# Expert weights laid out by long runs per partition, with strided reads on TensorE to match

## The chip, the cores and the metric

The kernel runs on one NeuronCore of one Trainium2 chip. The metric is the device time of one execution in microseconds. The kernel before was timed three times: 1833.4 us in the median, 1829.88 and 1841.77 us at the ends.

## The reference, cut to what matters

One inference step of a two-layer decoder trunk for 512 prompt tokens and 32 sample tokens, all in float32, D = 1024. Each of the two layers has an attention part and then a mixture of experts; only the experts bear on this change. A router gives each token two of 32 experts. Each expert is a gated MLP with a first ("up") matrix of 1024 x 512 and a second ("down") matrix of 256 x 1024:

```python
for g in range(N_GROUPS):
    up = jnp.einsum('td,edf->tef', t, w_up[g])
    gate, val = jnp.split(up, 2, axis=-1)
    hid = jax.nn.silu(gate) * val * comb[:, g, :, None]
    out = out + jnp.einsum('tef,efd->td', hid, w_down[g])
```

The sums run over d (1024 terms) in the first product and over f (256 terms) in the second. The order in which the terms of a sum are grouped is free: any assignment of d to a partition and a step is right, as long as both operands of the product use the same one.

## The kernel before, in words

The program is written by hand, engine by engine, and every engine follows its own fixed order; semaphores tie them together. After the routing of a layer, each expert owns 64 slots, and two experts make a pair of 128 slots. There are 16 pairs per layer.

One pair goes like this. GpSimd gathers the 128 token rows of the pair into `xg` (slots on the partitions, 1024 features along the row) by an indirect DMA (L539). TensorE turns `xg` into `xgT` with eight 128x128 transposes (`turn_rows`, L831 to L836); in a transpose the data is the stationary operand, loaded into the array, and the identity is the moving one. ScalarE copies the result out of PSUM (`turn_copy`, L1366). Then for each of the two experts TensorE computes the up product (L855): for 4 blocks of 128 of the 512 outputs, and for 8 steps k over the 1024 features, the stationary operand is a 128x128 block of `WU[b]` and the moving operand are the 64 columns of `xgT[:, k]`. Each of these float32 products appears in the trace as two weight loads and two matmuls. ScalarE takes the SiLU (L1382), VectorE multiplies gate and value into `hid` (L1848), and the down product (L867) has `hid` as its stationary operand and 512 columns of `WD[b]` as its moving one. ScalarE scales the result (L1388) and writes it to DRAM (L1392).

The order on TensorE inside the loop is: up products of the pair (L855), transposes of the next pair (L835), down products of the pair (L867). Two pairs are unrolled (q = 0 and 1), and each has its own two weight buffers, so `WU` and `WD` have four buffers. The queue of SyncE loads an expert's weights (L444 and L446 in `expert`) into a buffer as soon as TensorE has finished the down product of the expert that used it (`down_done`), in all 32 experts per layer, 3 MB each. TensorE waits for both of an expert's loads (`exp_in`) before its up product.

In the weights' layout before, feature d = 128 k + p lies on partition p at step k. So a partition's piece of the up matrix is eight separate runs of 512 floats (2 KB), and of the down matrix two runs of 1024 floats (4 KB). Both stationary operands, `xg[:, 128 kk : 128 kk + 128]` and `WU[b][:, k, 128 f : 128 f + 128]`, are read as 128 neighbouring floats per partition. A third set of code (`more`, L875 to L892) serves experts with more than 64 tokens.

Of the kernel before, what the change touches and what calls it, by code (L numbers as in the profile page):

```python
# [23 lines left out]
P = 128  # L24
D = 1024
KD = D // P
# [19 lines left out]
SLOTS = 64  # L46
# [74 lines left out]
def build(nc, x_prompt, x_sample, mem_prompt, state_ret, cache_fox_k, cache_fox_v, cache_fox_logf, cache_mem_k,  # L121
# [7 lines left out]
    def S(name):  # L129
        if name not in sems:  # L130
            sems[name] = ctx.enter_context(nc.semaphore(name))
        return sems[name]

    with ctx:
# [31 lines left out]
        def view(t, at, *shape, rows=(0, P)):  # L166
            n = int(np.prod(shape))
            v = t[rows[0]:rows[1], at:at + n]
            if len(shape) == 2:
                v = v.rearrange("p (a b) -> p a b", a=shape[0])  # L170
            elif len(shape) == 3:
                v = v.rearrange("p (a b c) -> p a b c", a=shape[0], b=shape[1])
            return v
# [5 lines left out]
        def bank(b, lo=0, hi=512, rows=(0, P)):  # L179
            return ps[rows[0]:rows[1], b * 512 + lo:b * 512 + hi]  # L180
# [6 lines left out]
        ident = C("ident")  # L187
# [108 lines left out]
        WU = [view(big, 0, KD, 512), view(big, 4096, KD, 512), view(ring, 0, KD, 512), view(ring, 4096, KD, 512)]  # L296
        WD = [view(big, 8192, 2, D), view(big, 8192 + 2048, 2, D), view(mix_t, 0, 2, D), view(mix_t, 2048, 2, D)]

        xg, yb = view(work, 0, D), view(work, D, D)
        xgT = view(work, 2 * D, KD, P)  # L300
        sg = view(work, 3 * D, 2, P)
        hid = view(work, 3 * D + 256, 2, 2, SLOTS)
        sgx = view(work, 3 * D + 512, 2, P)
# [76 lines left out]
        def _(sp):  # L380
# [55 lines left out]
            def mem_values(l):  # L436
                sp.wait_ge(S("tok_done"), l + 1)
                for b in range(DB):
                    sp.dma_start(mvc[:, b], cache_mem_v[l, b].rearrange("(t p) h d -> p t (h d)", p=P)) \
                        .then_inc(S("mv_in"), 16)  # L440

            def expert(l, e, b):

                sp.dma_start(WU[b], w_up[l].rearrange("g e (k p) f -> p (g e) k f", p=P)[:, bass.ds(e, 1)]  # L444
                             .rearrange("p a k f -> p (a k) f")).then_inc(S(f"exp_in{b}"), 16)
                sp.dma_start(WD[b], w_down[l].rearrange("g e (k p) f -> p (g e) k f", p=P)[:, bass.ds(e, 1)]  # L446
                             .rearrange("p a k f -> p (a k) f")).then_inc(S(f"exp_in{b}"), 16)

            def experts(l):

                sp.wait_ge(S("wo_mm"), 10 * (l + 1))
                for b in range(2):
                    expert(l, b, b)
                sp.wait_ge(S("rt_mm"), NT * (l + 1))
                for b in range(2, 4):
                    expert(l, b, b)
                ln_params(2 * l + 1)
                with sp.Fori(1, NE // 4) as r:
                    for b in range(4):
                        sp.wait_ge(S("down_done"), r * 4 + (NE * l + b - 3))  # L460
                        expert(l, r * 4 + b, b)
                sp.wait_ge(S("lists"), l + 1)
                more = sp.value_load(lists[0:1, 16:17], min_val=0, max_val=MORE)
                with sp.If(more > 0):
                    with sp.Fori(0, more) as x:
                        sp.wait_ge(S(f"more_step{l}"), x * 9 + 1)
                        e = sp.value_load(lists[0:1, bass.ds(x, 1)], min_val=0, max_val=NE - 1)
                        sp.dma_start(WU[0], w_up[l].rearrange("g e (k p) f -> p (g e) k f", p=P)
                                     [:, bass.ds(e, 1)].rearrange("p a k f -> p (a k) f")) \
                            .then_inc(S(f"more_w{l}"), 16)  # L470
                        sp.dma_start(WD[0], w_down[l].rearrange("g e (k p) f -> p (g e) k f", p=P)
                                     [:, bass.ds(e, 1)].rearrange("p a k f -> p (a k) f")) \
                            .then_inc(S(f"more_w{l}"), 16)
                sp.wait_ge(S("down_done"), NE * (l + 1))


# [168 lines left out]
        def _(pe):  # L645
            mm, tr = nc.tensor.matmul, nc.tensor.transpose
# [184 lines left out]
            def turn_rows():  # L831
                for half in range(2):
                    for k in range(4):
                        kk = 4 * half + k
                        last = tr(bank(2 + half, P * k, P * k + P), xg[:, kk * P:kk * P + P], ident)  # L835
                return last  # L836

            def experts(l):

                s = l * PAIRS  # L840
                g = l * (PAIRS + 1)
                if l == 0:
                    pe.sem_inc(S("xg_free"), 1)
                pe.wait_ge(S("slots"), l + 1)
                pe.wait_ge(S("xg_in"), 16 * (g + 1))
                turn_rows().then_inc(S("xg_free"), 1)
                with pe.Fori(0, PAIRS // 2) as r:
                    for q in range(2):
                        pe.wait_ge(S("xgt"), r * 2 + (g + q + 1))
                        for j in range(2):  # L850
                            b = 2 * q + j
                            pe.wait_ge(S(f"exp_in{b}"), r * 32 + (16 * s + 32))
                            for f in range(4):
                                for k in range(KD):
                                    last = mm(bank(j, SLOTS * f, SLOTS * f + SLOTS), WU[b][:, k, P * f:P * f + P],  # L855
                                              xgT[:, k, SLOTS * j:SLOTS * j + SLOTS], start=(k == 0),
                                              stop=(k == KD - 1))
                            last.then_inc(S("up_done"), 1)
                        pe.wait_ge(S("xg_in"), r * 32 + (16 * (g + q) + 32))
                        turn_rows().then_inc(S("xg_free"), 1)  # L860
                        pe.wait_ge(S("y_ev"), r * 2 + (s + q + 1))
                        for j in range(2):
                            b = 2 * q + j
                            pe.wait_ge(S("hid"), r * 4 + (2 * (s + q) + j + 1))
                            for half in range(2):
                                for f in range(2):
                                    last = mm(bank(4 + half, rows=(SLOTS * j, SLOTS * j + SLOTS)), hid[:, j, f, :],  # L867
                                              WD[b][:, f, 512 * half:512 * half + 512], start=(f == 0),
                                              stop=(f == 1))
                            last.then_inc(S("down_done"), 1)  # L870
                more = pe.value_load(lists[0:1, 16:17], min_val=0, max_val=MORE)
                pe.wait_ge(S("xgt"), g + PAIRS + 1)
                pe.wait_ge(S("y_ev"), s + PAIRS + 1)
                pe.sem_inc(S(f"more_step{l}"), 1)
                with pe.If(more > 0):  # L875
                    with pe.Fori(0, more) as x:
                        pe.wait_ge(S(f"more_step{l}"), x * 9 + 2)
                        pe.wait_ge(S(f"more_x{l}"), x * 16 + 16)
                        turn_rows().then_inc(S(f"more_step{l}"), 1)
                        pe.wait_ge(S(f"more_step{l}"), x * 9 + 4)  # L880
                        pe.wait_ge(S(f"more_w{l}"), x * 32 + 32)
                        for f in range(4):
                            for k in range(KD):
                                last = mm(bank(0, P * f, P * f + P), WU[0][:, k, P * f:P * f + P], xgT[:, k, :],
                                          start=(k == 0), stop=(k == KD - 1))
                        last.then_inc(S(f"more_step{l}"), 1)
                        pe.wait_ge(S(f"more_step{l}"), x * 9 + 7)
                        for half in range(2):
                            for f in range(2):
                                last = mm(bank(4 + half), hidx[:, f, :], WD[0][:, f, 512 * half:512 * half + 512],  # L890
                                          start=(f == 0), stop=(f == 1))
                        last.then_inc(S(f"more_step{l}"), 1)  # L892
# [3 lines left out]
            for m in range(2):  # L896
                for half in range(2):
                    j = 2 * m + half
                    if j >= 2:
                        pe.wait_ge(S("mt_cp"), j - 1)  # L900
                    for k in range(4):
                        kk = 4 * half + k
                        last = tr(bank(2 + j % 2, P * k, P * k + P), mem_rows[:, m, kk * P:kk * P + P], ident)
                    last.then_inc(S("mt_mm"), 1)
            pe.wait_ge(S("mt_cp"), 4)
            for l in range(LAYERS):
                for kv in range(2):
                    n = 2 * l + kv
                    pe.wait_ge(S(f"mkv_w{n % 3}"), 16 * (n // 3 + 1))
                    for m in range(2):  # L910
                        j = 4 * l + 2 * kv + m
# [7 lines left out]
                for hp in range(2):  # L919
                    for m in range(2):  # L920
                        o = P * (2 * hp + m)
                        last = tr(bank(2 + l, o, o + P), memkv[:, l, m, P * hp:P * hp + P], ident)
# [1183 lines left out]
```

## Time and profile before

| | |
|---|---|
| median of the runs | 1833.4 us (1829.88 to 1841.77) |
| span of the profiled execution, first to last instruction | 1837.7 us |
| TensorE matmul busy | 1576.0 us, 86% of the span |
| TensorE weight load busy | 1306.9 us, 71% |
| VectorE, ScalarE, GpSimd busy | 485.0, 403.8, 128.7 us |
| DMA | 340.35 MB in 161797 packets, 185 GB/s over the span |

Apart from the span, no time of the profiled execution is shown. The two expert loops are the stretches in which both TensorE and the DMA engines are near full (about 490 to 836 us and 1432 to 1778 us). PE is TensorE's matmul row and PEld its weight-load row; they overlap. The durations of single matmuls overlap too, so the pace of a stream of them is read from the chain of waits or from starting times, not from the mean duration.

### The profile page before, as it was taken

The numbers are of one execution on the slowest core, as the hardware profiler recorded it, in microseconds if no ns is written. First come the engines' busy times: TensorE is split into PE (matmuls) and PEld (weight loads), VectorE is DVE, ScalarE is ACT, GpSimd is POOL, SyncE is SP. The second block draws the span as 40 slices with busy tenths as digits, with TensorE's granted clock in tenths as the row PEclk, the third lists the DMA queues.
The fourth block names the chain that finished last, engine by engine and source line by source line (L and its number), as shares of the span: only waits on it lengthen the run. The fifth ranks groups of instructions, "written<-read, shape, count | busy, mean of one in ns | idle before, by whom it ended". The sixth has DMA issues, their size and how long they took to land.

```text
span 1837.7 us, 24383 instructions
## 1 busy us (share of the span) xinstructions
PE 1576.0 (86%) x10102; PEld 1306.9 (71%) x10102; DVE 485.0 (26%) x989; ACT 403.8 (22%) x789; POOL 128.7 (7%) x180
## 2 busy tenths in 40 slices
PE   7989986788599999992899899995885899999960
PEld 6889974465588878881799877854564788878850
DVE  2361175444200000004511067125345000000007
ACT  3112122410011122212222246114200121212110
POOL 0200000000000000003300010000000000000013
PEclk9989996797589999996897979897886599999985
DMA  7612126102659999974114220226007299999943
GB/s 291 258 56 100 47 80 210 44 24 99 247 200 357 360 361 346 349 286 172 42 36 142 75 87 1 87 75 187 12 24 289 73 346 361 362 354 345 357 159 106
DMA packets 161797, 340.35 MB, mean 185 GB/s; under 512 B 18610, under 2 KB 53570, under 8 KB 161474
## 3 DMA queue, kind: packets, MB, share of 16 engines
q1 hardware_dynamic: 143698, 274.98, 42.1%
q0 software_dynamic: 13424, 47.65, 7.4%
q10 hardware_dynamic: 4608, 16.78, 2.2%
q8 instruction: 48, 0.79, 0.2%
q14 instruction: 19, 0.16, 0.0%
HBM read 299.57 MB, written 39.81 MB: 185 GB/s over the span
## 4 chain that ended last, share of the span: by engine, by line
PE 81%; DVE 10%; DMA 4%; ACT 3%; issue 1%; POOL 0%; ACTq 0%; SPq 0%; POOLq 0%; DVEq 0%
PE ps L855 27%; PE ps L867 9%; PE ps L665 8%; PE ps L666 8%; PE ps L667 8%; PE ps L835 2%; PE ps L1123 2%; PE ps L915 2%; PE ps L1145 2%; PE ps L786 1%; PE ps L1191 1%; DVE small L1708 1%; DVE x_rows L1716 1%; DMA weight_ring<-in_w_in_a_dram 1%; PE ps L754 1%
## 5 line engine op out<-in xcount | busy, mean ns | idle before, releaser
L855 PEld LDWEIGHTS ps<-work,expert_weights 128*128 128x128 f32 x2048 | 255.9, 210 | 14.7 <-issue 14.7
L855 PE MATMUL ps<-work,expert_weights 128*128 128x64 f32 x2048 | 258.2, 294 | 2.5 <-ACT work L1368 2.5
L855 PEld LDWEIGHTS ps<-work,weight_ring 128*128 128x128 f32 x2048 | 229.9, 192 | 13.0 <-issue 13.0
L855 PE MATMUL ps<-work,weight_ring 128*128 128x64 f32 x2048 | 232.1, 275 | 0.0
L1848 DVE TENSOR_TENSOR work<-ps,work 128x128 f32<-128x128 f32 x64 | 18.7, 292 | 686.3 <-ACT work L1382 686.3
L666 PE MATMUL ps<-weight_ring_r,mix_cols_r 128*128 128x384 f32 (+3 forms) x360 | 121.3, 338 | 0.0
L667 PE MATMUL ps<-mix_cols_r,weight_ring_r 128*128 128x272 f32 x352 | 102.4, 291 | 0.0
L1382 ACT ACTIVATE work<-ps 128x128 f32<-128x128 f32 x64 | 17.8, 278 | 370.3 <-PE ps L855 370.3
L867 PE MATMUL ps<-expert_weights,work 128*64 128x512 f32 x256 | 89.0, 608 | 0.0
L867 PE MATMUL ps<-mix_cols,work 128*64 128x512 f32 x256 | 86.7, 598 | 0.0
L1388 ACT ACTIVATE work<-ps,small 128x512 f32<-128x512 f32 x64 | 40.5, 684 | 144.0 <-PE ps L867 144.0
L666 PEld LDWEIGHTS ps<-weight_ring_r,mix_cols_r 128*128 128x128 f32 (+1 forms) x360 | 67.3, 187 | 4.2
L665 PE MATMUL ps<-expert_weights_r 128*128 128x512 f32 (+1 forms) x160 | 68.3, 427 | 0.4 <-DVE mix_cols_r L1700 0.4
L665 PE MATMUL ps<-weight_ring_r,mix_cols_r 128*128 128x384 f32 (+3 forms) x200 | 68.1, 342 | 0.0
L667 PE MATMUL ps<-weight_ring_r,x_cols_r 128*128 128x384 f32 (+3 forms) x200 | 67.3, 338 | 0.0
L666 PE MATMUL ps<-weight_ring_r,expert_weights_r 128*128 128x512 f32 (+1 forms) x160 | 67.1, 420 | 0.0
L667 PEld LDWEIGHTS ps<-mix_cols_r,weight_ring_r 128*128 128x128 f32 x352 | 67.1, 191 | 0.0
L667 PE MATMUL ps<-expert_weights_r,mix_cols_r 128*128 128x512 f32 (+1 forms) x160 | 66.8, 418 | 0.0
L867 PEld LDWEIGHTS ps<-expert_weights,work 128*64 128x64 f32 x256 | 28.3, 139 | 49.7 <-issue 47.3
L659 PE MATMUL ps<-const,x_rows 128*128 128x128 f32 (+1 forms) x160 | 24.6, 302 | 45.5 <-DVE weight_ring_r L1689 26.9
L867 PEld LDWEIGHTS ps<-mix_cols,work 128*64 128x64 f32 x256 | 27.7, 136 | 47.6 <-issue 44.9
L665 PE MATMUL ps<-mix_cols_r,weight_ring_r 128*128 128x272 f32 x176 | 51.8, 294 | 9.0 <-DVE expert_weights L1891 9.0
(363 smaller groups left out, 2448.4 us busy)
## 6 DMA issues: line engine op xcount, KB each, us to landing
expert_weights<-in_w_up_dram SPq DMA_DIRECT2D x32, 2048.0 KB, 13.9
weight_ring<-in_w_up_dram SPq DMA_DIRECT2D x32, 2048.0 KB, 15.7
expert_weights<-in_w_down_dram SPq DMA_DIRECT2D x32, 1024.0 KB, 15.9
mix_cols<-in_w_down_dram SPq DMA_DIRECT2D x32, 1024.0 KB, 17.4
expert_rows<-work ACTq DMA_DIRECT2D x32, 512.0 KB, 8.6
weight_ring<-in_w_in_a_dram SPq DMA_DIRECT2D x8, 1536.0 KB, 6.5
expert_rows<-expert_weights POOLq DMA_DIRECT2D x16, 512.0 KB, 9.9
weight_ring<-in_w_o_dram SPq DMA_DIRECT2D x4, 2048.0 KB, 12.7
```

What stands on the lines that cost most here:

```text
L659: last = tr(bank(j % 2, n * k, n * k + n), X[0:n, i, kk * P:kk * P + P], ident[0:n, 0:n])
L665: mm(o, a_r, b_r, start=(k == 0), stop=False)
L666: mm(o, a_r, b_lo, start=False, stop=False)
L667: return mm(o, a_lo, b_r, start=False, stop=(k == KD - 1))
L835: last = tr(bank(2 + half, P * k, P * k + P), xg[:, kk * P:kk * P + P], ident)
L855: last = mm(bank(j, SLOTS * f, SLOTS * f + SLOTS), WU[b][:, k, P * f:P * f + P], xgT[:, k, SLOTS * j:SLOTS * j + SLOTS], start=(k == 0), s ...
L867: last = mm(bank(4 + half, rows=(SLOTS * j, SLOTS * j + SLOTS)), hid[:, j, f, :], WD[b][:, f, 512 * half:512 * half + 512], start=(f == 0) ...
L915: last = mm(bank(4 + j % 4, 0, 256), memT[:, k, P * m:P * m + P], mem_chunk_view(n)[:, k, :], start=(k == 0), stop=(k == KD - 1))
L1123: last = mm(bank(b, o, o + P * (i + 1)), qT[f, h // 2, P * i:P * i + P], kT[f, h // 2, 0:P * (i + 1)], start=True, stop=True)
L1145: last = mm(bank(7, FD * i, FD * i + FD), fprT[:, h % 2, o:o + P], V[:, q, FD * h:FD * h + FD], start=(q == 0), stop=(q == i))
L1388: last = af(yb[:, 512 * half:512 * half + 512], bank(4 + half), ACT.Copy, scale=wslot[:, bass.ds(i, 1)])
L1848: v.tensor_tensor(hid[:, j].rearrange("p f n -> p (f n)"), bank(j, 2 * SLOTS, 4 * SLOTS), sg[:, j, :], ALU.mult).then_inc(S("hid"), 1)
```

## The change

Feature d = 8 p + k now lies on partition p at step k, and hidden feature f = 2 p + k of the down matrix on partition p at step k. A partition's piece of the up matrix is thus one run of 4096 floats (16 KB) and of the down matrix one run of 2048 floats (8 KB). The number, size and order of the loads stay the same. To match, the transposes take columns k, k + 8, k + 16, ... of `xg` (every eighth float, 32 bytes apart), and the up product takes every second float of `WU[b]` (8 bytes apart), so that hidden feature 2 c + f comes out on partition c of block f. The moving operands and the down product read as before.

```diff
+        xg_cols = xg.rearrange("p (c k) -> p k c", k=KD)
+
+        def up_cols(b, k, f):
+            return WU[b].rearrange("p k (v c f) -> p k v f c", v=2, f=2)[:, k, f // 2, f % 2, :]
+
...
+            def up_rows(l, e):
+                return w_up[l].rearrange("g e (p k) f -> p (g e) (k f)", p=P)[:, bass.ds(e, 1)] \
+                    .rearrange("p a f -> p (a f)")
+
+            def down_rows(l, e):
+                return w_down[l].rearrange("g e (p k) f -> p (g e) (k f)", p=P)[:, bass.ds(e, 1)] \
+                    .rearrange("p a f -> p (a f)")
+
             def expert(l, e, b):
 
-                sp.dma_start(WU[b], w_up[l].rearrange("g e (k p) f -> p (g e) k f", p=P)[:, bass.ds(e, 1)]
-                             .rearrange("p a k f -> p (a k) f")).then_inc(S(f"exp_in{b}"), 16)
-                sp.dma_start(WD[b], w_down[l].rearrange("g e (k p) f -> p (g e) k f", p=P)[:, bass.ds(e, 1)]
-                             .rearrange("p a k f -> p (a k) f")).then_inc(S(f"exp_in{b}"), 16)
+                sp.dma_start(WU[b].rearrange("p k f -> p (k f)"), up_rows(l, e)).then_inc(S(f"exp_in{b}"), 16)
+                sp.dma_start(WD[b].rearrange("p k f -> p (k f)"), down_rows(l, e)).then_inc(S(f"exp_in{b}"), 16)
...
-                        last = tr(bank(2 + half, P * k, P * k + P), xg[:, kk * P:kk * P + P], ident)
+                        last = tr(bank(2 + half, P * k, P * k + P), xg_cols[:, kk, :], ident)
...
-                                    last = mm(bank(j, SLOTS * f, SLOTS * f + SLOTS), WU[b][:, k, P * f:P * f + P],
+                                    last = mm(bank(j, SLOTS * f, SLOTS * f + SLOTS), up_cols(b, k, f),
                                               xgT[:, k, SLOTS * j:SLOTS * j + SLOTS], start=(k == 0),
                                               stop=(k == KD - 1))
```

The `more` code gets the same edits.

## Rows read from the trace of the kernel before

**Rows 1.** The page: engines in 40 slices; then the chain, by engine and line.

```profile
PE   7989986788599999992899899995885899999960
PEclk9989996797589999996897979897886599999985
DMA  7612126102659999974114220226007299999943
...
PE 81%; DVE 10%; DMA 4%; ACT 3%; issue 1%; POOL 0%; ACTq 0%; SPq 0%; POOLq 0%; DVEq 0%
```

**Rows 2.** Chain of waits: start us, us, what; head of layer 0's loop, then two pairs.

```profile
478.78 7.87 DMA work<-stream_rows,ints
486.79 1.95 PE ps L835 x8
489.99 27.56 PE ps L855 x128
517.55 1.71 PE ps L835 x8
519.26 6.50 PE ps L867 x16
...
587.75 14.44 PE ps L855 x128
602.19 0.88 PE ps L835 x8
603.07 5.35 PE ps L867 x16
608.42 14.44 PE ps L855 x128
```

**Rows 3.** Who waited for whom on PE: us in total, times, longest us.

```profile
PE ps L835 <- DMA work<-stream_rows,ints: 19.1, 2, 9.9
PE ps L855 <- ACT work L1368: 2.5, 2, 1.3
```

**Rows 4.** Timeline of one pair: start us, us, engine line op.

```profile
586.16 0.37 SPq L444 DMA_DIRECT2D weight_ring<-in_w_up_dram  x1
...
601.91 0.92 PEld L835 LDWEIGHTS ps<-const,work 128*128 128x128 f32 x8
602.53 0.29 DVE L1848 TENSOR_TENSOR work<-ps,work 128x128 f32<-128x128 f32 x1 [6.86 <-ACT work L1382]
603.10 1.08 ACT L1368 ACTIVATE work<-ps 128x512 f32<-128x512 f32 x2 [0.60 <-PE ps L835]
604.21 0.96 POOL L539 DMA_INDIRECT work<-stream_rows,ints  x1 [0.79 <-POOL ints L536]
```

**Rows 5.** Stretches: us, busy per engine, PEclk, DMA share, GB/s.

```profile
490.00:517.50 27.50, 27.50 (x129) 27.50 (x130) 0.29 (x1) 1.43 (x2) 0.87 (x1) 0.50 0.07 20
546.40:829.00 282.60, 282.60 (x2102) 233.36 (x2102) 7.88 (x27) 57.32 (x95) 14.88 (x26) 1.00 0.93 339
```

**Rows 6.** Weight loads by line, whole span: xcount, then busy us, mean ns of one.

```profile
L855 PEld LDWEIGHTS ps<-work,expert_weights 128*128 128x128 f32 x2048 | 255.9, 210 | 14.7 <-issue 14.7
L855 PEld LDWEIGHTS ps<-work,weight_ring 128*128 128x128 f32 x2048 | 229.9, 192 | 13.0 <-issue 13.0
L835 PEld LDWEIGHTS ps<-const,work 128*128 128x128 f32 x272 | 34.0, 158 | 19.4 <-issue 19.4
```

**Rows 7.** Chain of waits: router products, 36 moving columns on 128 loaded ones.

```profile
1376.34 1.98 PE ps L786 x16
```

**Rows 8.** Timeline: starts of successive matmuls with 512 moving columns.

```profile
378.72 0.39 PE L667 MATMUL ps<-expert_weights_r,mix_cols_r 128*128 128x512 f32 x1
378.95 0.39 PE L665 MATMUL ps<-expert_weights_r 128*128 128x512 f32 x1
379.17 0.40 PE L666 MATMUL ps<-weight_ring_r,expert_weights_r 128*128 128x512 f32 x1
379.41 0.40 PE L667 MATMUL ps<-expert_weights_r,mix_cols_r 128*128 128x512 f32 x1
```

**Rows 9.** VectorE reductions by shape: neighbouring floats (L2028), then strided ones.

```profile
L2028 DVE TENSOR_REDUCE small<-work 128x1 f32<-128x512 f32 x12 | 8.1, 676 | 0.0
L2028 DVE TENSOR_REDUCE small<-work 128x1 f32<-128x128 f32 x12 | 3.4, 286 | 0.4
L2069 DVE TENSOR_REDUCE work<-work 128x64 f32<-128x768 f32 x4 | 5.9, 1480 | 0.1
L1754 DVE TENSOR_REDUCE work<-work 128x8 f32<-128x32 f32 x10 | 2.1, 208 | 0.3
```

**Rows 10.** DMA issues of the page: KB each, median us from issue to landing.

```profile
mix_cols<-in_w_down_dram SPq DMA_DIRECT2D x32, 1024.0 KB, 17.4
expert_rows<-work ACTq DMA_DIRECT2D x32, 512.0 KB, 8.6
work<-stream_rows,ints POOLq DMA_INDIRECT x34, 5.0
```

**Rows 11.** DMA by queue from 20.0 to 22.5 us (runs of 8.5 to 12 KB).

```profile
DMA packets 94, 1.07 MB, mean 427 GB/s; under 512 B 6, under 2 KB 6, under 8 KB 6
```

**Rows 12.** DMA by queue, whole span, and 479 to 490 us.

```profile
DMA packets 161797, 340.35 MB, mean 185 GB/s; under 512 B 18610, under 2 KB 53570, under 8 KB 161474
...
DMA packets 788, 2.76 MB, mean 251 GB/s; under 512 B 76, under 2 KB 76, under 8 KB 788
```

More of the change, by code:

```diff
@@ L467, in experts @@
                         e = sp.value_load(lists[0:1, bass.ds(x, 1)], min_val=0, max_val=NE - 1)
[L468 to L473, printed above, removed]
+                        sp.dma_start(WU[0].rearrange("p k f -> p (k f)"), up_rows(l, e)).then_inc(S(f"more_w{l}"), 16)
+                        sp.dma_start(WD[0].rearrange("p k f -> p (k f)"), down_rows(l, e)).then_inc(S(f"more_w{l}"), 16)
                 sp.wait_ge(S("down_done"), NE * (l + 1))
@@ L883, in experts @@
                             for k in range(KD):
-                                last = mm(bank(0, P * f, P * f + P), WU[0][:, k, P * f:P * f + P], xgT[:, k, :],
+                                last = mm(bank(0, P * f, P * f + P), up_cols(0, k, f), xgT[:, k, :],
                                           start=(k == 0), stop=(k == KD - 1))
```

## The prediction

> **What bounds the kernel now.** I began with the slices and the chain of waits [rows 1]. In two stretches of about 350 us, the expert loops, TensorE and the DMA engines are both nearly full, so the first question is which of them sets the pace. The chain answers it: 81% of it is TensorE, and inside the loop [rows 2] it never leaves it. A pair of experts is 14.44 us of up products, 0.88 us of transposes and 5.35 us of down products, 20.67 us together, the same to 0.01 us from pair to pair. A loop that waited for transfers would not be so regular. The list of waits agrees [rows 3]: TensorE waits for no weight load at all, only for the first gather of each layer (19.1 us in two waits). The DMA engines are 93% busy in the loop [rows 5], but with work that is done just ahead of its use. So a transfer that gets cheaper gives nothing here, and an instruction on TensorE that gets dearer is paid in full.
>
> What sets the 14.44 us? 128 load-and-matmul pairs make 14.44 / 128 = 113 ns each. The router's products stream only 36 columns over the same 128 loaded ones and still come every 1.98 / 16 = 124 ns [rows 7], so the moving columns are not the bound; loading 128 stationary columns is. The transposes come every 0.88 / 8 = 110 ns and are bound by the same thing. Both strides of the change sit exactly on this loading.
>
> **DMA side of the change.** It removes short runs. 64 experts had 1024 runs of 2 KB and 256 of 4 KB each, 81,920 of the 161,797 packets [rows 12]; afterwards they have 128 of 16 KB and 128 of 8 KB, 16,384. The only long runs in the trace (8.5 to 12 KB) move at 427 GB/s with the engines full [rows 11], against 339 GB/s at a share of 0.93, which is 365 GB/s of a full share, in the loop [rows 5]. So the weights should land 5 to 15% sooner. I price this at zero, because TensorE waits for none of it. The cover is this: a buffer is reloaded from 586.16 on [rows 4] and next needed at 608.42 [rows 2], 22 us later, and the loads land after 17.4 us in the median [rows 10].
>
> If it went the other way and loads became a quarter slower, they would bound the loop; rows 11 speak against that. Long packets could also delay what shares the engines. The gather has from 604.21 to 602.19 + 20.67 = 622.86, 18.6 us, for 5.0; the write of the results has about 19 us for 8.6 [rows 2, 4, 10]. At 427 GB/s, 26.7 bytes per ns and engine, a 16 KB packet takes 0.61 us, so even eight of them in the way of an engine's eight packets add 4.9 us: hidden in the loop.
>
> Exposed is only the first gather of each layer, 7.87 us in the chain at 478.78 [rows 2], which overlaps the tail of the first weight loads [rows 12]. If that tail has gone, it could fall to 5.0: 2 x 2.9 = 5.8 us gained. If the long packets hold it up, at most the same is lost. I take zero.
>
> **Transposes, 32 bytes apart.** No strided stationary operand is in the trace, so I bound it. The lower end is no cost. For the other end, VectorE's reductions show what distant reads cost [rows 9]: over neighbouring floats the slope is (676 - 286) / 384 = 1.02 ns per element on a fixed 156 ns; 32 elements at steps of 32 bytes take (208 - 156) / 32 = 1.63 ns each, and 768 at steps of 256 bytes (1480 - 156) / 768 = 1.72 ns each. So 32 bytes cost nearly as much as 256: it looks like a limit of one distant read per 1.7 ns. Loading takes an element per 110 / 128 = 0.86 ns, twice as fast as that limit. At 1.72 ns a load of 128 would take 220 ns, and a transpose +110 ns.
>
> I take this value, as the SBUF read is the same kind of read and the step is the very one of the row. Eight transposes are then 1.76 us for 0.88. Nothing hides it: the down product after them has its `hid` at 602.53 + 0.29 = 602.82 and starts at 603.07, just when the transposes end [rows 2, 4]. Of the 34 turns (272 / 8, [rows 6]) the first two of each layer run at the granted half clock (0.50, [rows 5]) at 214 ns a transpose already, where 220 hardly shows. 30 turns x 0.88 = **+26.4 us**.
>
> Behind the turn ScalarE's copy (1.08 us) and the gather move by 0.9 us, with the room named above.
>
> **Up product, 8 bytes apart.** 4096 loads [rows 6]. Between ends of nothing and a doubling I look for the nearest row. The moving operand of 512 neighbouring floats comes every 0.23 us [rows 8], so that port advances through 2048 bytes in 230 ns, 8.9 bytes per ns. A load with steps of 8 bytes advances through 1024 bytes in 113 ns, 9.1 bytes per ns: the same pace, already reached by TensorE. Seen from VectorE's row, if one distant read brings both floats of a pair, 64 reads x 1.72 = 110 ns fit in 113. So I take zero, and as its mild bound 7 ns (a fixed part added to the 110): 4096 x 7 ns = 29 us.
>
> The Trainium skill ("Advanced Engine Details and Errata", SBUF Cachelines) says that SBUF is read in lines of 16 bytes and that two accesses to a line are needed to absorb its latency. By that rule 8-byte steps are free and 32-byte steps are not. The trace shows the second half on VectorE alone [rows 9]; no row shows either on TensorE.
>
> **Sum.** +26.4 on the profiled span of 1837.7 makes 1864.1; that span is 4.3 us above the median of the runs, so the forecast in their terms is 1833.4 + 26.4 = **1860 us**.
>
> **Rivals.**
>
> *Neither stride costs anything* (the loading of the array, not the read, takes the 110 ns). For it: VectorE's limit need not be that of TensorE's port, and the strided read may run ahead of the loading. Against it: 0.86 ns per element at 32 bytes is a pace of 37 bytes per ns, four times what any row shows. It gives 1833, or 1828 with the shorter gathers. The point that decides is whether eight transposes in the loop stay at 0.88 us. The layout being cut back into short packets belongs here too: it would leave the loop as it is.
>
> *Every strided load is slow, the up product's too.* If each float costs 1.72 ns, also where two lie together, a load is 220 ns. 256 of the 4096 loads run at half clock at 27.56 / 128 = 215 ns and don't feel it; 3840 x 107 ns = 411 us, with the transposes' 26: 2271 us. For it: neither row 9 has pairs, so sharing is a guess. Against it: rows 8. It decides as soon as the loop's 14.44 us grows.
>
> *Faster.* What could give over 1% is the clock: the first up stage of each layer runs at half clock, 27.56 us for 14.44 [rows 2, 5]. If earlier weights and gathers kept TensorE from its idle time before it, 2 x 13.1 + 5.8 = 32 us would go, 1801 without and 1828 with the transposes' cost. Against it: the idle time there comes from the routing on VectorE, which stays.
>
> **How the numbers follow.** The forecast has 0.50, nothing at all 0.30, the slow up product 0.12, faster 0.08. One percent, 18 us, is what a measurement of this kernel can tell from no change. Slower is the forecast but for 0.04 (a price of the transposes under two thirds of mine), and the slow up product: 0.58. Same is 0.34. The range takes in the two likeliest: from 1828 less the 4 us of the runs' spread, 1824, to 1860 + 29 for the mild cost of the up product and a few more for spread, 1895. That leaves out most of 0.12 and 0.08. The forecast's own range is 1850 to 1890.
>
> **What would show it.** In the chain of the changed kernel: eight transposes near 1.76 us instead of 0.88, at 1.95 and 1.71 as before at the head of a layer, the up products still 14.44 us, a pair 21.55 us instead of 20.67. In the DMA rows: about 96,000 packets for 161,797, and a share in the loop below 0.90. Transposes at 0.88 would prove the price wrong; up products over 14.5 us, the zero on them; a wait of L855 for a weight load, the claim that transfers don't bound. The prediction is most exposed in that both its prices are taken from other reads than those that change.

## The result: 1.2% slower, by another term than the forecast's

The changed kernel takes 1858.61 us in the median (1853.85 to 1860.86, 4 runs), against 1836.06 us (1829.88 to 1841.77, 4 runs) for the kernel before. The ratio is 1.0117, with a 95% interval of 1.0087 to 1.0147. The forecast was 1860 us, 26.4 us above the one median known then; measured are 22.6 us between the medians. The time came out; the way to it did not.

The two profiled executions span 1837.7 and 1859.3 us, 21.6 us apart. The chain of waits of the changed kernel (start us, us, what) shows the head of layer 0's loop and two pairs of experts; it answers to [rows 2], with L862 the up products, L842 the transposes and L874 the down products:

```profile
479.99 5.94 DMA work<-stream_rows,ints
486.06 1.96 PE ps L842 x8
489.26 27.56 PE ps L862 x128
516.83 1.71 PE ps L842 x8
518.54 7.12 PE ps L874 x16
...
547.16 15.22 PE ps L862 x128
562.38 0.93 PE ps L842 x8
563.31 5.35 PE ps L874 x16
568.66 15.22 PE ps L862 x128
```

A pair takes 568.66 - 547.16 = 21.50 us for 20.67. Of these 0.83 us the transposes have 0.05 (0.93 for 0.88), where the forecast had 0.88. The up products have 0.78 (15.22 for 14.44), where it had nothing. The 27.56 us at half clock did not change. Layer 1 shows the same and has its own head:

```profile
1432.31 5.91 DMA work<-stream_rows,ints
1441.56 27.56 PE ps L862 x128
1470.83 5.47 PE ps L874 x16
1476.29 15.22 PE ps L862 x128
```

Two terms make up the loops' part. 30 pairs x 0.83 = +24.9 us; the first gathers 5.94 and 5.91 us for 7.87 and 7.27, together -3.3 us. Their sum, +21.6, equals the difference of the spans, but part of this fit is chance: the first down products of the two layers (7.12 and 5.47 us for 6.50 and 6.52) give -0.4, and the program outside the loops +0.3.

The weight loads by line (xcount, then busy us, mean ns of one), which answer to [rows 6], show both strides in the length of a single load, but a length is not a price: 158 to 204 ns for the transposes' loads cost 6 ns of pace each.

```profile
L862 PEld LDWEIGHTS ps<-work,expert_weights 128*128 128x128 f32 x2048 | 266.9, 213 | 14.7 <-issue 14.7
L862 PEld LDWEIGHTS ps<-work,weight_ring 128*128 128x128 f32 x2048 | 242.4, 196 | 13.0 <-issue 13.0
L842 PEld LDWEIGHTS ps<-const,work 128*128 128x128 f32 x272 | 37.1, 204 | 16.1 <-issue 16.1
```

The transfers did what the change says. First the page's packets, which answer to [rows 12], then the stretch of [rows 5] (us, busy per engine, PEclk, DMA share, GB/s), then the issues of [rows 10] (KB, us to landing):

```profile
DMA packets 96261, 340.35 MB, mean 183 GB/s; under 512 B 18610, under 2 KB 53570, under 8 KB 79554
```

```profile
546.40:829.00 282.60, 282.60 (x1998) 233.30 (x1997) 7.58 (x26) 55.74 (x94) 14.83 (x26) 1.00 0.89 338
```

```profile
mix_cols<-in_w_down_dram SPq DMA_DIRECT2D x32, 1024.0 KB, 17.0
expert_rows<-work ACTq DMA_DIRECT2D x32, 512.0 KB, 9.7
```

65,536 packets fewer, the same bytes, a busy share of 0.89 for 0.93. The write of the results lands 1.1 us later (9.7 for 8.6), hidden as forecast. That 16 KB packets delay it is not shown: with the up matrix back in short runs (e2) it takes 9.6 us.

### The profile page after: what moved, and what is told of

Read it like the earlier page. It is cut to its first block, busy times and chain, and to the rows that moved or that the text cites. A ratio compares the mean times of both kernels' runs of the same rounds, so it can differ in the third digit from the quotient of the medians.

```text
span 1859.3 us, 24383 instructions
## 1 busy us (share of the span) xinstructions
PE 1598.6 (86%) x10102; PEld 1333.1 (72%) x10102; DVE 485.0 (26%) x989; ACT 403.4 (22%) x789; POOL 128.5 (7%) x180
## 4 chain that ended last, share of the span: by engine, by line
PE 81%; DVE 10%; DMA 4%; ACT 3%; issue 1%; POOL 0%; ACTq 0%; SPq 0%; POOLq 0%; DVEq 0%
PE ps L862 28%; PE ps L874 9%; PE ps L672 8%; PE ps L674 8%; PE ps L673 8%; PE ps L842 2%; PE ps L1130 2%; PE ps L922 2%; PE ps L1152 2%; PE ps L793 1%; PE ps L1198 1%; DVE small L1715 1%; DVE x_rows L1723 1%; DMA weight_ring<-in_w_in_a_dram 1%; PE ps L761 1%
## 5 line engine op out<-in xcount | busy, mean ns | idle before, releaser
L862 PEld LDWEIGHTS ps<-work,expert_weights 128*128 128x128 f32 x2048 | 266.9, 213 | 14.7 <-issue 14.7
L862 PE MATMUL ps<-work,expert_weights 128*128 128x64 f32 x2048 | 269.2, 299 | 2.5 <-ACT work L1375 2.5
L862 PEld LDWEIGHTS ps<-work,weight_ring 128*128 128x128 f32 x2048 | 242.4, 196 | 13.0 <-issue 13.0
L862 PE MATMUL ps<-work,weight_ring 128*128 128x64 f32 x2048 | 244.6, 282 | 0.0
L874 PE MATMUL ps<-expert_weights,work 128*64 128x512 f32 x256 | 88.6, 607 | 0.0
L874 PE MATMUL ps<-mix_cols,work 128*64 128x512 f32 x256 | 86.7, 599 | 0.0
L874 PEld LDWEIGHTS ps<-expert_weights,work 128*64 128x64 f32 x256 | 28.2, 139 | 48.7 <-issue 47.0
L874 PEld LDWEIGHTS ps<-mix_cols,work 128*64 128x64 f32 x256 | 27.7, 136 | 46.8 <-issue 44.9
## 6 DMA issues: line engine op xcount, KB each, us to landing
expert_weights<-in_w_down_dram SPq DMA_DIRECT2D x32, 1024.0 KB, 15.2
```

The source lines that it names most:

```text
L862: last = mm(bank(j, SLOTS * f, SLOTS * f + SLOTS), up_cols(b, k, f), xgT[:, k, SLOTS * j:SLOTS * j + SLOTS], start=(k == 0), stop=(k == KD ...
```

## The experiments

Two theories stood at the start. **A**: the loss is the up product's strided load. **B**: the loss comes from the new transfers, for instance from long packets written into SBUF while TensorE reads it. After them came the question what a step costs and why the transposes escape.

**e1: the 8-byte step undone alone.**

```diff
-            return WU[b].rearrange("p k (v c f) -> p k v f c", v=2, f=2)[:, k, f // 2, f % 2, :]
+            return WU[b][:, k, P * f:P * f + P]
...
-                sp.dma_start(WD[b].rearrange("p k f -> p (k f)"), down_rows(l, e)).then_inc(S(f"exp_in{b}"), 16)
+                sp.dma_start(WD[b], down_rows(l, e)).then_inc(S(f"exp_in{b}"), 16)   # down_rows: "(k p)" again
```

> Undoes the 8-byte step alone: the up matrix keeps its 16 KB runs and the transposes their 32-byte step, but the stationary operand of the up product is 128 neighbouring floats again, and the down matrix has its two 4 KB runs again. Theory A (the loss is the up product's strided load, 118.9 ns for 112.8): the up stage goes back to 14.44 us, the turn stays at 0.93, a pair takes 20.72 us, and the kernel ends at the time of before less about 2 us (two gathers 1.9 us shorter each, 30 turns 0.05 us longer): ratio to before 0.997 to 1.001. Rival B (the loss comes from the new transfers, say from 16 KB packets written into SBUF while TensorE reads it): the up stage stays near 15.2 us and the ratio near 1.012.

Measured: ratio to before 1.0003 (0.9981 to 1.0025). Its chain of waits:

```profile
558.75 14.44 PE ps L862 x128
573.18 0.93 PE ps L842 x8
574.12 5.35 PE ps L874 x16
```

The up stage is back at 14.44 us with the 16 KB packets still there, and the transposes keep their 0.05 us. B is out for the up matrix (e3 takes in the down matrix too).

**e2: the 8-byte step alone, with the up matrix in short runs.** The edit is the mirror of e1: `xg[:, kk * P:kk * P + P]` in the turns, `"(k p)"` in `up_rows`, the up product's step kept.

> The other half: the up matrix has its eight 2 KB runs and the transposes read neighbouring floats as before; the down matrix keeps its 8 KB run, and so the up product its 8-byte step. Theory A: up stage 15.22 us, turn 0.88, a pair 21.45 us, the kernel 1.012 to 1.015 times before. Rival B: the up stage is back near 14.44 to 14.7 us, as two thirds of the bytes travel as before.

Measured: ratio 1.0144 (1.0119 to 1.017). Chain of waits:

```profile
564.72 15.22 PE ps L862 x128
579.94 0.88 PE ps L842 x8
580.82 5.35 PE ps L874 x16
```

A pair takes 21.45 us, 30 x 0.78 = 23.4 us over before. The step alone carries the loss. Its chain has 23.4 us where the change's has 21.6, since the short runs keep the long first gather (7.80 us); the two ratios' intervals overlap, so the times alone do not show this difference.

**e3: the long runs alone.** Both stationary operands are read as neighbours.

> Only the transfers are changed, both matrices in long runs; both stationary operands are read as neighbouring floats, which pairs the wrong features (the products are not the reference's). Theory A: up 14.44 us, turn 0.88 us, a pair 20.67 us, the gain of the transfers alone visible: first gathers near 5.9 us for 7.9 and 7.3, the kernel 3 to 4 us (0.2%) below before. Rival B: up near 15.2 us, slower than before by over 1%.

Measured: ratio 0.9986 (0.9965 to 1.0008). The up stage is 14.44, the turn 0.88 us, the first gathers 6.17 and 6.00 us:

```profile
474.12 6.17 DMA work<-stream_rows,ints
...
540.51 14.44 PE ps L862 x128
554.95 0.88 PE ps L842 x8
555.83 5.35 PE ps L874 x16
```

Three microseconds from the gathers are 0.2%; the time is not shown to differ from before, as a gain of this size would not be. By the interval the transfers bring this kernel 0.35% at most. The gathers' gain is not a fixed 3 us either: over all runs the two first gathers take 7.3 to 7.9 us where the up matrix comes in short runs and 5.7 to 7.2 us where it comes in long ones.

**e4 to e6: other steps.** The same 128 floats per load are taken from the weight buffer at wider steps. e4 is

```diff
-            return WU[b].rearrange("p k (v c f) -> p k v f c", v=2, f=2)[:, k, f // 2, f % 2, :]
+            return WU[b].rearrange("p k f -> p (k f)").rearrange("p (c j) -> p j c", j=32)[:, 4 * k + f, :]
```

and the others differ in the number of floats in a step (8, 16, 31, 4) and in where each load starts.

> As the changed kernel, but the up product's stationary operand takes every 32nd float (128 bytes apart) of the weight buffer, again 128 floats (which weights are multiplied changes, so the products are not the reference's). Theory C (a strided load costs a fixed 6 ns, whatever the step): up stage 15.22 us as with 8 bytes. Rival D (the price is of distance or of lines touched, each float read alone costs VectorE's 1.7 ns): 128 x 1.72 = 220 ns a load, up stage about 28 us at full clock, the kernel over 350 us slower. Rival E (the price grows with the step in small amounts, as 0.05 ns per float and 4 bytes of step): up stage 16 to 40 us, in proportion.

> As the changed kernel, but the up product's stationary operand takes every 8th float (32 bytes apart), the transposes' own step (which weights are multiplied changes). With every 32nd float a load took 28.11 / 128 = 219.6 ns, at either clock, which is 1.72 ns per float; with every 2nd 118.9; the transposes with every 8th took 6 ns more than with neighbours. Theory C2 (a fixed 6 ns up to some step, a read limit of 1.7 ns per float beyond it): up stage 15.22 us. Rival E2 (the up product's loads feel 32 bytes although the transposes don't): 17 to 28 us.

> The same with every 16th float (64 bytes apart). It lies between the two known steps. If the limit is one read per 1.7 ns that begins beyond 32 bytes, 28.1 us as with 128 bytes. If the step's price grows with the number of memory rows or banks that a step skips, a value between, near 20 us. If only 128 bytes and its multiples hurt, 15.2 us.

> The same with every 31st float (124 bytes apart). Theory F (distance alone counts): 28.1 us like 32 floats. Theory G (banks: a power of two hits the same bank each time, an odd step spreads over the banks): 15.2 to 16 us.

> As the changed kernel, but the up product's stationary operand takes every 4th float (16 bytes apart; other weights than the reference's). Known by now: neighbours 112.8 ns a load, every 2nd float 118.9, every 8th 239.5, every 16th 218.6, every 31st 232, every 32nd 219.6. Theory H (two floats of one 16-byte piece come with one read, each read taking about 1.7 ns): from 16 bytes on every float is alone, so 215 to 240 ns a load and an up stage of 27.5 to 31 us. Rival I (the limit begins between 16 and 32 bytes): 15.2 to 16 us.

One time each, in the order of steps 4, 8, 16, 31 and 32: 2347.0, 2388.32, 2287.64, 2342.22 and 2305.3 us. One up stage from the chain of waits of each, in the same order:

```profile
565.11 30.06 PE ps L862 x128
```

```profile
569.87 30.65 PE ps L862 x128
```

```profile
556.37 27.98 PE ps L862 x128
```

```profile
566.27 29.71 PE ps L862 x128
```

```profile
561.45 28.11 PE ps L862 x128
```

Divided by 128 loads, with the two known steps in front:

| step in floats | bytes | ns per load | 16-byte pieces touched | ns per piece |
|---|---|---|---|---|
| 1 | 4 | 112.8 | 32 | (not the bound) |
| 2 | 8 | 118.9 | 64 | 1.86 |
| 4 | 16 | 234.8 | 128 | 1.83 |
| 8 | 32 | 239.5 | 128 | 1.87 |
| 16 | 64 | 218.6 | 128 | 1.71 |
| 31 | 124 | 232.1 | 128 | 1.81 |
| 32 | 128 | 219.6 | 128 | 1.72 |

Between a step of 2 and of 4 the price jumps; beyond 4 it hardly moves. What fits all rows is a load that pays per 16-byte piece of SBUF that it touches, about 1.7 to 1.9 ns each, with two floats of one piece for one price. With neighbours there are 32 pieces, about 60 ns, hidden behind something that takes 113. At 8 bytes there are 64; at the 1.83 and 1.87 ns of steps 4 and 8 they take 117 to 120 ns, which has just become the bound. So theory C, a fixed 6 ns, is out, and so are its successor in e5, E's proportion to the step, and G's banks (31 costs no less than 32). In e5b and e5c I had "20 us" and "15.2 us" among the outcomes; neither came. Two things stay open. A step of 3 floats, which would touch 96 pieces, was not tried. And why 16 and 32 floats cost less than 4, 8 and 31 is not explained. A run with the load cut into two runs of neighbours (e7) gave no time, so nothing shows what a break between two runs costs by itself.

Is that the engine's clock? The question has weight, because in these runs the clock fell to half during the up stage, and at half clock neighbours take 27.56 / 128 = 215 ns a load too. So a stage's mean says little by itself, least of all the 219 ns of steps 16 and 32, and full-clock loads have to be read at a stage's beginning. Here are stretches (us, PE busy, PEld busy, ..., PEclk, DMA share, GB/s): 5 us of a stage of the kernel before, then the beginnings of stages with steps 4, 8 and 32, then a stretch at half clock with a step of 8:

```profile
525.75:530.75 5.00, 5.00 (x46) 5.00 (x46) 0.00 (x0) 2.55 (x3) 0.00 (x0) 1.00 0.86 272
```

```profile
527.31:532.31 5.00, 5.00 (x22) 5.00 (x22) 0.00 (x0) 2.55 (x3) 0.00 (x0) 1.00 0.92 359
```

```profile
531.96:535.00 3.04, 3.04 (x14) 3.04 (x14) 0.00 (x0) 1.92 (x3) 0.00 (x0) 1.00 0.83 323
```

```profile
526.09:528.90 2.81, 2.81 (x14) 2.81 (x14) 0.00 (x0) 1.69 (x3) 0.00 (x0) 1.00 0.79 327
```

```profile
540.00:562.00 22.00, 22.00 (x94) 22.00 (x94) 0.29 (x1) 0.28 (x1) 0.00 (x0) 0.50 0.41 173
```

At the full clock (1.00, 2.4 GHz) 46 loads of neighbours come in 5.00 us, but 22 with a step of 4; with steps of 8 and 32 it is 13 to 14 loads in some 3 us. At the half (0.50, 1.2 GHz) 94 loads with a step of 8 come in 22.00 us. That is 200 to 235 ns a load at both levels of the clock. The piece's price is thus a time and not a number of the engine's cycles; this would also be why the 8-byte step costs nothing in the 27.56 us at half clock. Most loads of e4 to e6 ran at half clock, so the table's last column is the price at that level; at full clock it is known within some 10% from these stretches, and closely for a step of 8 from e10 below. The Trainium skill ("SBUF — State Buffer", Door 1, the note on SBUF cachelines) says that two hits in a 16-byte line are needed for full bandwidth and adds that four floats are how far one can stride for free in fp32. The runs agree with the first up to 6 ns, and not with the second: a step of four floats doubles the load.

**e10 and e11: why the transposes escape.** Their step is 32 bytes, where a product's load pays 127 ns more, and they paid 6. e10 makes the turns by ordinary products with the identity; e11 does so with neighbouring floats (and the up matrix in short runs, so that the features still match).

```diff
-                        last = tr(bank(2 + half, P * k, P * k + P), xg_cols[:, kk, :], ident)
+                        last = mm(bank(2 + half, P * k, P * k + P), xg_cols[:, kk, :], ident, start=True, stop=True)
```

> The changed kernel with the turns made by ordinary float32 products with the identity instead of transposes; the stationary operand still takes every 8th float. In the changed kernel the transposes' loads lost 6 ns by 32 bytes, where the up product's lost 127. Theory J (a float32 product's load reads its operand differently from a transpose's, so that the kind of instruction decides): eight turns are 16 loads of about 240 ns, 3.8 us for 0.93. Rival K (the short burst of eight loads at the end of the up stage is what protects them): 16 x 119 = 1.9 us.

> Control of the last one: turns by ordinary products with the identity, neighbouring floats (the up matrix in short runs as before, the down matrix and the 8-byte step as in the changed kernel). 16 loads at 113 ns: 1.8 us under both theories.

Measured: 1950.07 and 1894.45 us, one time each. A turn in the chain of waits of e10, then of e11:

```profile
564.02 3.88 PE ps L842 x16
```

```profile
564.17 1.84 PE ps L842 x16
```

3.88 / 16 = 243 ns against 1.84 / 16 = 115 ns a load. This stretch of e10 has the full clock:

```profile
564.02:567.90 3.88, 3.88 (x17) 3.76 (x18) 0.29 (x1) 0.28 (x1) 0.00 (x0) 1.00 0.64 270
```

In the same place, in a burst of 16 loads and with the same data, the step that costs a transpose 6 ns costs a product 128. It is also the table's price for 8 floats, now at full clock. Theory J holds: the kind of the load decides, K is out. What the difference is inside stays open. A float32 transpose has one load per tile and a product two [rows 6], and 116 ns for 128 distant floats is 0.91 ns each, half of a product's price; that a product's load reads each piece twice would fit, but nothing here shows it.

**e8 and e9: loads of 64 columns.** These were to part a price per load from a price per float. Each expert's outputs are computed on the lower half of the array's columns first, then on the upper:

```diff
-                            for f in range(4):
-                                for k in range(KD):
-                                    last = mm(bank(j, SLOTS * f, SLOTS * f + SLOTS), up_cols(b, k, f),
+                            for s0 in range(2):
+                              for f in range(4):
+                                for k in range(KD):
+                                    last = mm(bank(j, SLOTS * f, SLOTS * f + SLOTS, rows=(64 * s0, 64 * s0 + 64)),
+                                              up_cols(b, k, f)[:, 64 * s0:64 * s0 + 64],
```

e8 is the changed kernel with this, e9 is e1 with this.

> The changed kernel with the up product's loads cut in halves of 64 columns, twice as many (256 per pair of experts), every 2nd float as in the changed kernel. Compared with the next run. If the 6.1 ns are a fixed price of a strided load, the stage is 256 x 6.1 = 1.6 us longer than with neighbours; if they are 0.048 ns per float, 0.8 us; none if the 64 moving columns rather than the load set the pace there.

> Control of the 64-column run and the version that the experiments point to: up product's loads cut in halves of 64 columns, of neighbouring floats; up matrix in 16 KB runs with strided transposes, down matrix in its two 4 KB runs. With every 2nd float the same cut gave one time of 1777.6 us beside 1835.6 for before, up products about 14.77 us (57.7 ns a load), a pair 19.59 us. If the 6.1 ns are a fixed price of each strided load, the loads would come every 51.6 ns, unless the 64 moving columns (two passes each) hold them at or above half of 107 ns: then 54 to 57 ns, 0.2 to 1 us less per pair. If the price is per float, about 54.6 ns. Kernel: 1755 to 1780 us, ratio to before 0.957 to 0.97. If the DMA engines, by now near full, bound the loop, TensorE waits for weight loads appear and the ratio stays at 0.965 or above.

e8: one time of 1777.6 us beside 1835.64 for before. e9: **0.962 of before (0.9591 to 0.965)**, 1767.99 us (1764.55 to 1771.74), faster than both kernels. I had built it as a control and not foreseen that e8 would gain. Chain of waits of e9, the head of layer 0 and one pair (L863 up, L842 transposes, L876 down):

```profile
486.86 16.64 PE ps L863 x256
503.50 1.08 PE ps L842 x8
504.58 3.75 PE ps L876 x13
508.32 0.35 PE ps L863 x6
508.67 0.06 PE ps L876
...
585.26 0.35 PE ps L863 x6
585.61 0.06 PE ps L876
585.67 0.35 PE ps L863 x6
...
586.54 13.12 PE ps L863 x233
599.66 1.09 PE ps L842 x8
600.76 3.75 PE ps L876 x13
604.51 0.35 PE ps L863 x6
```

The number of loads doubles and their total time stays: 585.26 to 599.66 is 14.40 us for 256, 56 ns each. The gain lies elsewhere, in two places. First, the last down products and the first up products now alternate in the chain, so they run side by side, and the down products alone take 3.75 us of it for 5.35. The second expert's down product has the upper half of the array's columns (output rows 64 to 127), the next up product the lower; that this is what lets them overlap is argued, as the reverse order of the halves was not tried. A pair takes 604.51 - 585.26 = 19.25 us for 20.67; 30 of them are 43 us. Second, the first up stage of a layer takes 16.64 us for 27.56, as the clock rises within it: e9 has a granted clock of 0.97 from 490 to 510 us,

```profile
490.00:510.00 20.00, 20.00 (x285) 17.59 (x285) 0.58 (x2) 1.64 (x4) 1.13 (x2) 0.97 0.17 45
```

against 0.50 from 490.0 to 517.5 in the kernel before [rows 5]. In layer 1 the stage takes 16.76 us. These are 10.9 + 10.8 = 22 us. Together 65 of the 67.5 us between the spans (1837.7 and 1770.2).

Why the clock rises there is not shown. On the question put, e8's stage is 14.77 us, from 590.21 to 604.98 in its chain, or 57.7 ns a load, 1.8 ns for each of its 32 pieces: as the table has it. A price fixed at 6.1 ns per load would have allowed it too, so alone it would not have decided. No wait of TensorE for a weight load appears in e9, at a DMA share of 0.96 in the loop; whether a still shorter pair would meet one was not tried.

## Why the prediction was right, and where it was not

The time came out by luck: two errors of nearly the same size stood against each other.

- **What bounds the kernel: right.** TensorE's loads set the pace, the transfers don't. e3 shows the transfers' whole worth as 0.14%, with 0 to 0.35% open. The gathers at the head, priced at zero within 5.8 us either way, gave 3.3 us, on that side of the bounds where their competitor is gone.
- **Transposes, +26.4 us: wrong.** They cost 30 x 0.05 = 1.5 us. The step that failed is "the SBUF read is the same kind of read": I carried VectorE's 1.72 ns per distant float over to every stationary load. It comes near for a product's loads (1.87 ns at 32 bytes; the 1.72 at 128 bytes is of a stage mostly at half clock, where neighbours take 1.68, and is no proof), and not for a transpose's, which I had seen in the rows to come singly and not in pairs and did not ask why.
- **Up product, zero with a mild bound of 7 ns: the bound was the answer.** It cost 118.9 - 112.8 = 6.1 ns per load, 30 x 0.78 = 23.4 us. The working had the right form, two floats of a pair for one read, and the wrong margin: 64 x 1.72 = 110 seemed to fit below 113, and the 119 measured does not. The comparison with the moving stream (8.9 bytes per ns) supported the zero and was no evidence for it, since that stream takes four floats of each piece.
- **The sum.** 26.4 was forecast, 21.6 measured on the spans. The large term was wrong by -24.9, the zero by +23.4, and the gathers gave -3.3; that the first two nearly cancel is chance. The rows named to show it ("eight transposes near 1.76 us", "up products still 14.44 us", a pair of 21.55) came out as 0.93, 15.22 and 21.50. By the forecast's own tests the step on the transposes is refuted and so is the zero.
- **The rivals.** The slow up product (2271 us) is what e4 to e6 built, 2288 to 2388 us: its mechanism, a price for each float, is real from a step of 16 bytes on, and 8 bytes lie on the safe side of it (12 were not tried). Their times also hold what the half clock costs the other stages, 1.71 us a turn for 0.93, so the nearness to 2271 is no exact match. The rival on the clock named the right store of time, the half-clock head; e9 took it by what TensorE does in the stage, not by earlier transfers.

## What to carry to other kernels

A float32 stationary operand may be read with a step of two floats for some 5% of its load's pace, with a step of four or more it takes twice as long; if a layout needs a stride, give it to a float32 transpose, which bears 32 bytes for 6 ns. Long transfers bring next to nothing (here 0.35% at most) behind an engine that waits for none of them. Where loads set the pace and the moving side is short, try cutting them by columns of the array: here the number of loads doubled, their total time didn't, and products of the other stage ran beside them.

## What the hardware showed that I had not expected

- The same 32-byte step costs 6 ns in a transpose's load and 127 ns in a product's (0.93 us for 8; 30.65 us for 128).
- With 64-column loads and 64 moving columns the clock came up within the first stage of a layer (16.64 us), where 128-column loads with the same moving columns ran all of it at half clock (27.56 us).
- With slow loads the clock fell back to half in the middle of a fully busy stage (0.50 from 540 to 562 us with a step of 8), with TensorE's matmul row busy without a gap.
